# Experts of a sparse layer in 21 units of 128 slots instead of 25, with units of 96 + 32 slots for two experts

## What was changed

The experts run in 21 units. Two units hold one expert with 128 slots; 16 units hold an expert with 96 slots and, in the other 32, half of the list of a shorter one, which has its second half in the next unit; 3 units hold two experts with 64 slots each. The 96 slots are issued as a matmul of 64 columns and one of 32, beside the 32 columns of the other expert, so these units issue three matmuls per slice. There are five sets for the weights, and the first load into the fifth is issued when the ranks are known. A pass is repeated if a list among the first 18 is longer than 96, or a later one longer than 64.

```diff
@@ -1301,34 +1301,54 @@
-FULL, AT_ONCE = 18, 4
+ALONE, FULL, AT_ONCE = 2, 18, 4
+QUARTER, LONG = 32, 96
 FIRST_KEY = 2.0 ** 18
+SETS = 5
+SHARED_AFTER = (3, 6, 6)
 class Unit:
-    def __init__(self, col, sets):
-        self.col, self.sets = col, sets
-        self.pair = col % 3 == 2
-        self.ranks = [FULL + col // 3 * 2, FULL + col // 3 * 2 + 1] if self.pair else [col // 3 * 2 + col % 3]
+    def __init__(self, col, ranks, slots):
+        self.col, self.ranks, self.slots = col, ranks, slots
 def plan_units(experts_n):
-    shared = (experts_n - FULL) // 2
-    singles = [3 * (f // 2) + f % 2 for f in range(FULL)]
-    units = [Unit(col, [c]) for c, col in enumerate(singles[:AT_ONCE])]
-    for i in range(shared):
-        units.append(Unit(3 * i + 2, [0, 1]))
-        units += [Unit(singles[AT_ONCE + 2 * i + c], [2 + c]) for c in range(2)]
-    used = [0] * 4
+    triples = (FULL - ALONE) // 2
+    units = [Unit(f, [f], [[(0, P)]]) for f in range(ALONE)]
+    shared = FULL + triples
+    for i in range(triples):
+        for n in range(2):
+            f = ALONE + 2 * i + n
+            units.append(Unit(f, [f, FULL + i], [[(0, HD), (HD, LONG)], [(LONG, P)]]))
+        for i_, after in enumerate(SHARED_AFTER):
+            if after == i:
+                units.append(Unit(FULL + i_, [shared + 2 * i_, shared + 2 * i_ + 1], [[(0, HD)], [(HD, P)]]))
+    assert shared + 2 * len(SHARED_AFTER) == experts_n
+    needed = []
     for u in units:
-        u.use = [used[c] for c in u.sets]
-        for c in u.sets:
-            used[c] += 1
-    return units
+        needed += [r for r in u.ranks if r not in needed]
+    needed = list(range(AT_ONCE)) + [r for r in needed if r >= AT_ONCE]
+    left_by = {r: max(n for n, u in enumerate(units) if r in u.ranks) for r in needed}
+    place = {r: (c, 0) for c, r in enumerate(needed[:SETS])}
+    first_loads, todo = [(c, r) for c, r in enumerate(needed[:SETS])], needed[SETS:]
+    for n, u in enumerate(units):
+        u.sets, u.loads = [place[r] for r in u.ranks], []
+        for r in u.ranks:
+            if left_by[r] == n and todo:
+                c, use = place[r]
+                place[todo[0]] = (c, use + 1)
+                u.loads.append((c, todo.pop(0)))
+    assert not todo
+    assert all(c >= 2 for u in units[-2:] for c, _ in u.sets)
+    return units, first_loads
 def route_signals(s):
...
@@ -1369,17 +1389,18 @@
     g.xz = sig("token_rows_zeroed", 0)
-    units = plan_units(E)
+    units, first_loads = plan_units(E)
     U = len(units)
     even = [(U + 1) // 2, U // 2]
-    uses = [sum(c in u.sets for u in units) for c in range(4)]
+    loads = first_loads + [load for u in units for load in u.loads]
+    uses = [sum(c == at for at, _ in loads) for c in range(SETS)]
     g.row = sig("slot_row_steps", 1)
     g.ix = sig("slot_rows_ready", 1)
     g.sg = sig("slot_gates_ready", 1)
     g.cp = sig("place_limit_steps", 4)
     g.gx = [sig(f"tokens_gathered{j}", 16 * even[j]) for j in range(2)]
-    g.w13 = [sig(f"w1_w3_loaded{c}", 32 * uses[c]) for c in range(4)]
-    g.w2 = [sig(f"w2_loaded{c}", 16 * uses[c]) for c in range(4)]
+    g.w13 = [sig(f"w1_w3_loaded{c}", 32 * uses[c]) for c in range(SETS)]
+    g.w2 = [sig(f"w2_loaded{c}", 16 * uses[c]) for c in range(SETS)]
     g.xt = sig("tokens_transposed", U)
     g.to = sig("tokensT_ready", 2 * U)
     g.hm = sig("hidden_done", U)
...
@@ -1402,22 +1423,26 @@
     return g
-def weight_sets(s):
+def weight_sets(s, last_layer):
     n = s.KT * 2 * s.F + s.F // P * s.D
     at = s.KT * s.coff[-1] + s.KT * CHUNKS[-1] - 2 * n
-    assert at >= s.KT * s.coff[2]
-    return [s.r_win[:, at:at + n], s.r_win[:, at + n:at + 2 * n], s.r_proj[:, 15104:15104 + n], s.r_proj[:, 0:n]]
-CHOICE_STEPS, PLACE_STEPS, GATE_STEPS, RANK_STEPS = 14, 6, 6, 7
+    assert at >= s.KT * s.coff[2] and at >= n
+    return [s.r_win[:, at:at + n], s.r_win[:, at + n:at + 2 * n], s.r_proj[:, 15104:15104 + n], s.r_proj[:, 0:n],
+            s.r_win[:, at - n:at] if last_layer else s.r_tile[:, 8 * s.D - n:8 * s.D]]
+CHOICE_STEPS, PLACE_STEPS, GATE_STEPS, RANK_STEPS = 14, 6, 6, 8
 def route_experts(nc, s, g, layer):
     NT, KT, D, R, NG, E, F = s.NT, s.KT, s.D, s.R, s.NG, s.E, s.F
     bk, pairs, ins = s.banks, s.bank_pairs, s.ins
     w = s.r_proj
-    units = plan_units(E)
+    units, first_loads = plan_units(E)
     U = len(units)
     last_layer = layer == s.L - 1
...
@@ -1484,7 +1509,7 @@
         eng.reg_add(s.rounds_done[eng.engine], s.rounds_done[eng.engine], 1)
         eng.wait_ge(g.nr.sem, g.nr.at(layer, 4))
-        eng.reg_mov(s.rounds[eng.engine], eng.value_load(s.nrounds[0:1, 0:1], min_val=1, max_val=NT))
+        eng.reg_mov(s.rounds[eng.engine], eng.value_load(s.nrounds[0:1, 0:1], min_val=1, max_val=-(-NT * P // LONG)))
     def passes(eng):
         eng.reg_mov(s.rounds[eng.engine], 1)
...
@@ -1524,26 +1549,24 @@
                     sp.dma_start(w2[c], ins["w2"][layer, e].rearrange("(k p) n -> p k n", p=P)).then_inc(
                         g.w2[c].sem, 16)
-                def following(n):
-                    out = []
-                    for c in units[n].sets:
-                        u = next((u for u in units[n + 1:] if c in u.sets), None)
-                        if u:
-                            out.append((c, u.ranks[u.sets.index(c)]))
-                    return out
-                for c in range(AT_ONCE):
+                for c, e in first_loads[:AT_ONCE]:
                     if c == 3:
                         sp.wait_ge(g.h.sem, g.h.at(layer, NT))
-                    load_w13(c, c)
-                    load_w2(c, c)
+                    load_w13(c, e)
+                    load_w2(c, e)
                 sp.wait_ge(g.id.sem, g.id.at(layer, 1))
+                if not last_layer:
+                    sp.wait_ge(g.hs.sem, g.hs.at(layer, 16 * NT))
+                for c, r in first_loads[AT_ONCE:]:
+                    e = expert(r)
+                    load_w13(c, e)
+                    load_w2(c, e)
                 left = []
                 for n in range(U):
-                    taken = [(c, expert(r)) for c, r in following(n)]
+                    taken = [(c, expert(r)) for c, r in units[n].loads]
                     if taken:
                         sp.wait_ge(g.hm.sem, g.hm.at(done, n + 1))
                     for c, e in taken:
...
@@ -1683,13 +1706,17 @@
             def rank_slots(bank, c, rows, block):
-                to = bank[:, E * c:E * c + 27].rearrange("p (a b) -> p a b", b=3)
-                at = E * block
-                pe.matmul(to[:, :, 0:2], slots_t[rows, :],
-                          rank_of[rows, at:at + FULL].rearrange("p (a b) -> p a b", b=2), start=True, stop=True)
-                halves = rank_of[rows, at + FULL:at + FULL + 18].rearrange("p (a h) -> p h a", h=2)
+                to, of = bank[:, E * c:E * c + U], rank_of[rows, E * block:E * block + E]
+                pe.matmul(to[:, 0:FULL], slots_t[rows, :], of[:, 0:FULL], start=True, stop=True)
+                beside = to[P - QUARTER:P, ALONE:FULL].rearrange("p (a n) -> p n a", n=2)
+                shared = FULL + (FULL - ALONE) // 2
+                for n in range(2):
+                    pe.matmul(beside[:, n, :], slots_t[rows, QUARTER * n:QUARTER * (n + 1)], of[:, FULL:shared],
+                              start=True, stop=True)
+                halves = of[:, shared:E].rearrange("p (a h) -> p h a", h=2)
                 for h in range(2):
-                    mm = pe.matmul(to[HD * h:HD * (h + 1), :, 2], slots_t[rows, 0:HD], halves[:, h, :],
+                    mm = pe.matmul(to[HD * h:HD * (h + 1), FULL:U], slots_t[rows, 0:HD], halves[:, h, :],
                                    start=True, stop=True)
                 return mm
...
@@ -1758,13 +1786,11 @@
                 def parts(u):
-                    if u.pair:
-                        return [(slice(HD * h, HD * (h + 1)), c) for h, c in enumerate(u.sets)]
-                    return [(slice(0, P), u.sets[0])]
+                    return [(slice(a, b), c) for (c, _), blocks in zip(u.sets, u.slots) for a, b in blocks]
                 def hidden(n):
                     u, j = units[n], n % 2
-                    for c, use in zip(u.sets, u.use):
+                    for c, use in u.sets:
                         pe.wait_ge(g.w13[c].sem, g.w13[c].at(done, 32 * (use + 1)))
                     pe.wait_ge(g.to.sem, g.to.at(done, 2 * n + 2))
                     if n >= 2:
@@ -2009,21 +2035,24 @@
                                      ALU.is_equal))
                 step(v.tensor_scalar(rank_of[3 * E:P, E:2 * E], s.iota[3 * E:P, 0:E], rank[3 * E:P, :], None,
                                      ALU.is_equal))
-                step(v.tensor_scalar(limit, rank, float(FULL), float(HD), ALU.is_lt, ALU.mult))
+                link(v.tensor_scalar(alone, rank, float(ALONE), None, ALU.is_lt))
```

(32 more changed lines are left out.)

## What the kernel has to compute

```python
D_MODEL, SEQ, DEPTH, N_EXPERTS, TOP_K, D_EXPERT = 1024, 1024, 2, 32, 2, 256
def hierarchical_moe(xn, w_rg, b_rg, w_re, b_re, w1, w3, w2):
    # top-1 group of experts, then top-2 experts inside it
...
    def expert_block(args):          # the tokens of one expert
        xb, e = args
        hid = jax.nn.silu(xb @ w1[e]) * (xb @ w3[e])
        return hid @ w2[e]
...
    y = jnp.zeros((T, d), xn.dtype).at[buf_tok].add(ybuf * buf_gate[:, None].astype(ybuf.dtype))

def hybrid_layer(x, ...):
...
    h = x + mix @ w_o
    return h + hierarchical_moe(rmsnorm(h, norm2_g), w_rg, b_rg, w_re, b_re, w1, w3, w2)
```

## The kernel as it stood

| what | value |
|---|---|
| median of 2 runs | 2067.68 us (2066.73 to 2068.63) |
| the profiled execution, and its span | 2067.3 us, 2065.2 us |
| TensorE busy, share of the span | 1913.7 us, 93% |
| VectorE, ScalarE, GpSimd busy | 35%, 27%, 17% |
| DMA moved | 322.35 MB, 156 GB/s on average |
| hidden matmuls (L1774) of both layers | 1024 instructions |
| output matmuls (L1789), whole units with weights in r_proj | 256 instructions, 115.4 us busy |

### One profiled run, no edit

One profiled execution on the slowest core, in us unless ns is written; L12 is line 12 of the kernel. 1 busy time (PEld: TensorE's weight loads), 2 busy tenths in 40 slices (PEclk: granted clock), 3 DMA queues, 4 the chain that ended last, 5 costly groups with the idle time before them and its releaser, 6 DMA issues. The chain is left out here.

```text
span 2065.2 us, 25615 instructions
## 1 busy us (share of the span) xinstructions
PE 1913.7 (93%) x9312; PEld 1095.1 (53%) x9312; DVE 732.2 (35%) x2115; ACT 566.0 (27%) x1337; POOL 343.2 (17%) x388
## 2 busy tenths in 40 slices
PE   7999998999899799999699999899998998999992
PEld 4555556767555444444355555477674554444441
DVE  0111116676444332221221221266773443222214
ACT  1211226655322111111121211455562221111110
POOL 0333331021000111111013333211100001111110
PEclk9999999999999899999799999999999997999996
DMA  7000010020171389999722110000206115999976
GB/s 254 11 21 11 0 51 1 2 83 12 44 290 69 126 329 409 400 402 370 264 85 78 41 52 21 31 2 2 93 2 246 64 57 205 370 404 405 395 292 254
DMA packets 94635, 322.35 MB, mean 156 GB/s; under 512 B 22065, under 2 KB 36017, under 8 KB 78129
## 3 DMA queue, kind: packets, MB, share of 16 engines
q1 hardware_dynamic: 70704, 271.92, 34.4%
q0 software_dynamic: 14400, 33.58, 4.2%
q10 hardware_dynamic: 9408, 15.23, 2.1%
HBM read 296.56 MB, written 42.99 MB: 164 GB/s over the span
## 5 line engine op out<-in xcount | busy, mean ns | idle before, releaser
L426 PE MATMUL banks<-r_win,r_tile 128*128 128x384 f32 (+3 forms) x1536 | 530.7, 504 | 9.9 <-DMA r_win<-in_w_in 7.6
L426 PEld LDWEIGHTS banks<-r_win,r_tile 128*128 128x128 f32 x1536 | 292.4, 192 | 227.0 <-issue 61.2
L1625 PE MATMUL banks<-r_proj,r_tile 128*128 128x512 f32 x512 | 236.3, 603 | 0.0
L1774 PE MATMUL banks<-r_proj 128*128 128x512 f32 x512 | 225.0, 592 | 0.0
L1096 ACT ACTIVATE r_win<-r_win 128x256 f32<-128x256 f32 (+7 forms) x256 | 177.3, 695 | 28.5 <-DVE r_win L1168 20.7
L979 PE MATMUL banks<-r_win 64*128 64x512 f32 (+3 forms) x704 | 135.0, 503 | 19.6 <-DVE r_win L1140 10.3
L1774 PEld LDWEIGHTS banks<-r_proj 128*128 128x128 f32 x512 | 94.8, 190 | 107.1 <-issue 107.1
L1774 PE MATMUL banks<-r_win,r_proj 128*64 128x512 f32 (+1 forms) x512 | 132.8, 610 | 10.1 <-DMA r_win<-in_w 5.9
L1625 PEld LDWEIGHTS banks<-r_proj,r_tile 128*128 128x128 f32 x512 | 92.4, 191 | 92.8 <-issue 92.5
L2127 DVE SCALAR_TENSOR_TENSOR r_proj<-banks,rs,r_proj 128x256 f32<-128x256 f32 x50 | 24.2, 484 | 326.4 <-ACT r_proj L1868 326.4
L990 PE MATMUL banks<-fixed,r_win 128*128 128x128 f32 x984 | 132.4, 280 | 7.2 <-ACT r_win L1104 7.1
(11 more groups left out here) (222 smaller groups left out, 2039.9 us busy)
## 6 DMA issues: line engine op xcount, KB each, us to landing
r_win<-in_w SPq DMA_DIRECT2D x96, 1024.0 KB, 14.2
r_proj<-in_w SPq DMA_DIRECT2D x96, 1024.0 KB, 14.8
r_win<-in_w_in SPq DMA_DIRECT2D x6, 1536.0 KB, 20.1
r_proj<-in_w_o SPq DMA_DIRECT2D x2, 4096.0 KB, 14.2
residual<-r_tile ACTq DMA_DIRECT2D x16, 512.0 KB, 3.0
out<-r_tile SPq DMA_DIRECT2D x16, 512.0 KB, 7.6
r_win<-expert_rows SPq DMA_DIRECT2D x16, 512.0 KB, 10.7
r_proj<-expert_rows SPq DMA_DIRECT2D x16, 384.0 KB, 3.6
```

What stands on the lines that cost most here:

```text
L426: mm = pe.matmul(bk[b][:, 0:CHUNKS[c]], uT[j][:, k, :], w_ch[c][:, k, :], start=(k == 0), stop=(k == KT - 1))
L1625: mm = pe.matmul(bk[2 * (t % 2) + c][:, :], mix[t][:, k, :], s.w_o[:, k, 512 * c:512 * c + 512], start=(k == 0), stop=(k == KT - 1))
L1774: mm = pe.matmul(bk[2 + j][at, 0:2 * F].rearrange("p (c n) -> p c n", c=2), xT[j][:, k, at], w13[c][:, :, k, :], start=(k == 0), stop=(k = ...
```

## Forecast, written ahead of the run

TensorE and the weights' transfer were taken as two close limits in the expert stage; per layer 227 us more from mixed widths less 47 for four units makes 180, 360 over two layers: about 2425 us, range 2010 to 2500.

## Measured

The edit cost 16.5% of the run time.

| | median | runs |
|---|---|---|
| before | 2067.68 us | 2 |
| after | 2411.01 us | 2 (2408.23 to 2413.78) |
| ratio | 1.165 | 95% interval 1.161 to 1.170 |

The kernel became 343 us slower. From the page of the kernel after: the engines' busy time, the chain that ended last, the two costliest groups of hidden matmuls (L1800 is the line that was L1774), and the gathers.

What follows compares the result with a forecast made beforehand.

Steps and rivals of the forecast that it cites:

- its sum: Expert stage: 227 us more per layer from 16 x 12 slices, less 47 for four units; 360 over two layers.
- both cases: Expert stage: 64- and 32-column pieces take turns, 2425 us (slower 0.67), or run side by side, near 2015 (faster 0.25).
- the two signs read before: TensorE: 0.15 us lost after a unit of halves; 64*128 weight load waiting for 64*64 loads; read as shape changes emptying array.
- The other side: Expert stage: 64 and 32 columns run side by side, transfer leaves 26 of 47 us per layer, near 2015; faster 0.25.

## Looking back

### Why the prediction was right, and where its sum was off

The forecast was 2425 us, slower; the kernel took 2411.01 us, 343 more than before. The range of 2010 to 2500 took in both cases, so it is the mechanism and its price per slice that the runs bear out.

- **The cause, as forecast: pieces of 64 and of 32 columns don't run side by side.** In the kernel after, the piece of 64 columns of a slice starts at 807.86 us, those of 32 at 808.87, the next slice at 809.85, so a slice takes 1.99 us where a matmul of 128 columns took 6.87/8 = 0.86. A unit takes 25.5 us instead of 11.73, so 16 units add 16 x 13.77 = 220 us per layer, and the four units fewer take off only 47. With the 96 slots as three pieces of 32, and nothing else changed, the hidden step of a unit fell from 15.88 to 7.01 us and the kernel from 2411 to 2030.41 us. With 64 beside two pieces of 32 put into the 14 units of two experts of the kernel before, and nothing else of the change, that kernel took 2246.41 us instead of 2068.96. The mix of widths is thus both enough for the loss and needed for it.
- **It is not mainly the price of the changes of width.** With all slices of 64 issued first and all of 32 behind them, so that the width changes once between them in a step, the kernel still took 2324.77 us, and the hidden step 14.00 us instead of 15.88. That puts a change at 0.13 to 0.14 us. Of the 13.25 us that a unit loses against pieces of one width, 20 changes (14 in the hidden step, 6 in the output) make 2.70. The other 10.55 us, over 12 slices, are 0.88 us each: one more turn of the array per slice, as pieces of one width take 7.01/8 = 0.88 us. The Trainium skill, TensorEngine Tiling (Array Packing), Key Properties, says that a change of the tiling mode, not of the tile alone, drains the engine; the trace agrees (the 32 columns start 1.01 us after the 64), and shows that 64 beside 32 columns counts as such a change though their columns are apart.
- **Of the two signs read before, one was good and one weak.** The 0.15 us lost when a unit of two halves ended, against a unit of one expert, is close to the price of a change. The other was a weight load of another shape and on other rows, in the ranking of the slots, that began only when the loads before it were over. Those end at 1017.71 + 0.29 = 1018.00 us and the next begins at 1018.03; loads that merely follow one another would look the same. In the kernel after the delay is plain: the loads of the other width come after 0.81 us without any, where between the loads of four pieces of 32 there are 0.30 us.
- **The sum was 17 us too high (360 us more against 343), by the size of one term.** A slice was put at 1.18 us more than a whole one; it is (15.88 - 6.87)/8 = 1.13, because a turn was taken as 7.03/8 = 0.88 us, by the modelled end of the step, where the starts give 0.86, and a change as 0.15. That makes 16 x 12 x 1.13 = 217 us per layer instead of 227. Two parts that the sum left out nearly cancel: in layer one the first hidden matmul began 4.3 us later (712.41 instead of 708.07), and the wait ahead of the ranking at its end was 3.6 us shorter (5.74 instead of 9.32). So the stage ended 1189.20 - 1017.17 = 172 us later, near 217 - 47 = 170. The later start comes with a wait for the first gather that the kernel before didn't have:

```profile
709.06 1.97 PE L1784 MATMUL banks<-fixed,r_proj 128*128 128x128 f32 x8 [3.55 <-DMA r_proj<-residual,rs]
712.41 9.86 PE L1800 MATMUL banks<-r_win,r_proj 128*128 128x512 f32 x16 [1.38 <-DVE r_proj L2112]
```

The loads into the fifth set are issued at 700.76 us, beside that gather (700.26), and the first two gathers land 9.7 us after their issue, where they took 4.6 us before. That the loads delay them is likely, but it was not tried and stays open.

- **The other side was named rightly, and its gain put too high.** If the pieces ran side by side, the loads of the weights were to leave 26 us per layer of the 47 that four units take, a figure given without its working, ending near 2015 us. With three pieces of 32 the kernel took 2030.41 us, and layer one ended 1017.17 - 999.30 = 17.9 us earlier. TensorE waited 14.8 us for weights there, with the DMA engines busy all the time in most of the stage (417 and 421 GB/s in two stretches), and the granted clock was 0.93 and 0.92 in the stretches with the longer pauses, which the forecast had not counted.

### What to carry to other kernels

Cut the columns of the array into pieces of one width, the smallest that a unit needs: four pieces of 32 took 7.01 us where 64, 32 and 32 took 15.88, although the first are more instructions. If two widths can't be avoided, issue all of one ahead of the other; that saved changes (86 us here) but not the second turn. And before a unit of work is taken out, look at how busy the transfer under it is: with four pieces of 32, four units fewer were worth 18 us in layer one instead of 47, and with whole matmuls in place of the pieces only 20, because the weights came no sooner.

### What the runs showed of the hardware

Four pieces of 32 columns, each with a moving operand of 512 float32 values of its own instruction, ran in 7.01 us for 8 slices, against 6.87 us for one piece of 128. That difference, 0.14 us, is no more than the price of one change of width, and the last quarter of the columns did as well as the others. A whole unit took 12.25 us with them, from one first hidden matmul to the next, against 11.73.

In the kernel with three pieces of 32, after a wait of 8.7 us for weights, the next hidden step of a unit of two halves took 8.96 us where 7.09 is usual. After a wait of 3.4 us an output step took 878.24 - 872.08 = 6.16 us where 3.57 is usual, and after one of 2.7 us a hidden step took its usual time:

```profile
848.01 7.07 PE L1800 MATMUL banks<-r_proj 128*32 128x512 f32 x64 [2.75 <-DMA r_proj<-in_w]
...
872.08 6.23 PE L1815 MATMUL banks<-r_proj 128*32 128x512 f32 x32 [3.44 <-DMA r_proj<-in_w]
878.24 0.44 PE L1836 MATMUL banks<-fixed,r_proj 128*128 128x128 f32 x2
...
948.64 8.96 PE L1800 MATMUL banks<-r_win,r_proj 128*64 128x512 f32 x32 [8.68 <-DMA r_win<-in_w]
```

The granted clock tells why, in windows behind these three waits (columns as in rows 2):

```profile
848.00:855.00 7.00, 6.99 (x64) 2.36 (x64) 0.00 (x0) 0.00 (x0) 0.00 (x0) 1.00 1.02 421
...
872.08:877.00 4.92, 4.92 (x24) 1.19 (x28) 0.00 (x0) 0.00 (x0) 0.00 (x0) 0.50 1.03 427
...
948.64:952.40 3.76, 3.76 (x10) 1.35 (x12) 0.00 (x0) 0.00 (x0) 0.00 (x0) 0.50 1.02 426
```

Behind the two longer waits it was 0.50 (1.2 GHz) at first, behind the shortest 1.00 (2.4 GHz). So such a pause cost more than its own length: here 1.9 us on top of 8.7, and 2.6 on top of 3.4.
